# A hybrid decoder layer on eight cores: the tiles of the first stage in another order, the norm two blocks ahead, and the places of the third stage laid by length

### What is the reference?

```python
h = layer_norm(x) * (1 + scale) + shift            # adaLN, from c
proj = h @ w_in                                    # 1024 -> 8192
q_a, k_a, v_a, z_a, x_m, z_m, o_m, g_a, g_m = split(proj)

# branch A: q (12 heads of 128), k and v (4 heads), rotary, three dilated windows
q, k = rope(q_a) * 128 ** -0.5, rope(k_a)
outs, lses = zip(*[dilated_window_attention(q[g], k, v, dil, n) for g in range(3)])
o_att = sum(softmax(lses) * outs)                  # the "merge"
y_att = (o_att * silu(z_a)) @ w_pa

# branch B: conv, silu, an mLSTM in chunks of 128 tokens with a running state
xc = silu(causal_conv(x_m))
hm = mlstm_chunkwise(xc @ w_qm, xc @ w_km, x_m @ w_vm, gates)
hm = layer_norm(sigmoid(o_m) * hm) * mh_norm_w + skip_m * xc
y_m = (hm * silu(z_m)) @ w_pm

out = (sigmoid(g_a) * y_att + sigmoid(g_m) * y_m) @ w_out
y = layer_norm(2 ** 0.25 * x + gate * out) * ln_g + ln_b
```

### Which lines change?

It leaves the work as it is and alters its order. In the first stage the blocks after the first lay their tiles in another order (one value tile behind each two pairs or so), the norm of block a+2 is made at the end of block a (GpSimd's part behind its seventh pair), and turns, angle tables, statistics and loads of x move with it. In the third stage the four merges of a block are all in its first chunk, with the weights made in the chunk before; "ogt" goes to the head of the next block's first chunk; "pa" tiles stand between the "hnt" turns; "gm" leads "pm" by three tiles instead of two; dense tiles are dealt out by a COST and a SHARE instead of by their number; ACT's part of "y" is parted from that of DVE and GpSimd ("yg"). Hunks that only rename lists or follow the new order are left out.

```diff
@@ -382,12 +382,24 @@
 
-    A_ITEMS = [("k", 0), ("v", 0), ("k", 1), ("v", 1), ("q", 0), ("v", 2), ("q", 1), ("v", 3), ("q", 2), ("q", 3), ("q", 4), ("q", 5)]
-    PAIRS = [it for it in A_ITEMS if it[0] != "v"]
-    A_TILES = [(kind, n, f) for kind, n in A_ITEMS for f in ((0,) if kind == "v" else (0, 1))]
+    A_FIRST = [("k", 0), ("v", 0), ("k", 1), ("v", 1), ("q", 0), ("v", 2), ("q", 1), ("v", 3), ("q", 2), ("q", 3), ("q", 4), ("q", 5)]
+    A_LATER = [("k", 0), ("q", 0), ("v", 0), ("k", 1), ("q", 1), ("v", 1), ("q", 2), ("q", 3), ("v", 2), ("q", 4), ("q", 5), ("v", 3)]
+
+
+    TURNS = [{7: 0, 9: 1, 10: 2, 11: 3}, {3: 0, 5: 1, 7: 2, 9: 3}, {1: 0, 3: 1, 5: 2, 7: 3}]
+
+    def items(a):
+
+        return A_LATER if a else A_FIRST
+
+    def pairs(a):
+        return [it for it in items(a) if it[0] != "v"]
+
+    def tiles(a):
+        return [(kind, n, f) for kind, n in items(a) for f in ((0,) if kind == "v" else (0, 1))]
 
     def a_bank(a, kind, n, f):
-        return (a * len(A_TILES) + A_TILES.index((kind, n, f))) % 6
+        return (a * 20 + tiles(a).index((kind, n, f))) % 6
 
...
@@ -448,7 +460,11 @@
 
-        return [("gm", b, 0), ("gm", b, 1)] + [pl_ for j in range(6) for pl_ in (("pm", b, j), ("gm", b, j + 2))] + [("pm", b, 6), ("pm", b, 7)]
+        return [("gm", b, 0), ("gm", b, 1), ("gm", b, 2)] + [pl_ for j in range(5) for pl_ in (("pm", b, j), ("gm", b, j + 3))] + [("pm", b, 5), ("pm", b, 6), ("pm", b, 7)]
+
+
+    COST = {"hnt": 1, "pa": 4, "gm": 8, "pm": 8, "out": 8}
+    SHARE = {"in": 1, "S": 2, "st0": 3, "st1": 3, "st2": 3, "st3": 2, "num0": 3, "num1": 2, "q": 1}
 
...
@@ -456,55 +472,65 @@
         elif t == 1 and 1 <= it <= NBLK:
-            dense = [("hnt", b, j) for j in range(8)] + [("ogt", b, k) for k in range(4)] + [("pa", b, j) for j in range(4)] + GM_PM(b)[0:2]
-        elif t >= 2 and 1 <= it <= NBLK:
-            dense = [("pa", b, j) for j in range(4, 8)] + GM_PM(b)[2:8] if t == 2 else GM_PM(b)[8:16]
+            dense = [pl_ for j in range(4) for pl_ in (("hnt", b, 2 * j), ("pa", b, j), ("hnt", b, 2 * j + 1))] + GM_PM(b)[0:3]
+        elif t == 2 and 1 <= it <= NBLK:
+            dense = [("pa", b, j) for j in range(4, 8)] + GM_PM(b)[3:9]
+        elif t == 3 and 1 <= it <= NBLK:
+            dense = GM_PM(b)[9:16]
         chunk = []
         if it < NBLK:
-            c = 4 * a + t
             chunk = [("in", a, t)] if t or it else []
             chunk += [("q", a, i) for i in range(8)] if t == 0 else []
             chunk += [("in", a, t)] if t + it == 0 else []
             chunk += [("cb", a, t, 0), ("S", a, t), ("cb", a, t, 1), ("st", a, t, 0), ("cb", a, t, 2), ("st", a, t, 1),
-                     ("cb", a, t, 3), ("st", a, t, 2), ("st", a, t, 3), ("num", a, t, 0), ("num", a, t, 1)]
-        places = []
-
-        done = 0
+                      ("cb", a, t, 3), ("st", a, t, 2), ("st", a, t, 3), ("num", a, t, 0), ("num", a, t, 1)]
+        places = [("ogt", b, k) for k in range(4)] if t == 0 and 1 <= it <= NBLK else []
+
+        share = [SHARE.get(c_[0] + str(c_[-1]), SHARE.get(c_[0], 0)) for c_ in chunk]
+        total = sum(COST[d_[0]] for d_ in dense)
+        taken = 0
         for i, c_ in enumerate(chunk):
             places.append(c_)
-            upto = (i + 1) * len(dense) // len(chunk)
-            places += dense[done:upto]
-            done = upto
-        places += dense[done:]
-
-        late = []
-        if it < NBLK and t > 0:
-            late.append(("hn", a, t - 1))
+            while dense and taken + COST[dense[0][0]] / 2 <= total * sum(share[:i + 1]) / sum(share):
+                taken += COST[dense[0][0]]
+                places.append(dense.pop(0))
+        places += dense
+
+        def behind(mark, *new):
+            at = [i for i, p_ in enumerate(places) if mark in (p_[0], p_[0] + str(p_[-1]))] or [len(places) - 1]
+            places[at[-1] + 1:at[-1] + 1] = new
+
+
+        if it < NBLK and t:
+            behind("hnt7" if t == 1 and it else "S", ("hn", a, t - 1))
         if 1 <= it <= NBLK and t == 0:
-            late.append(("hn", b, 3))
+            behind("q3" if it < NBLK else "ogt3", ("hn", b, 3))
         if it >= 2 and 1 <= t < 3:
-            late += [("y", it - 2, 2 * t - 2), ("y", it - 2, 2 * t - 1)]
-        at = 1
-        for l_ in late:
-            while at < len(places) and places[at][0] not in ("q", "S", "st", "pa", "pm") or ("hnt", b, 7) in places[at:]:
-                at += 1
-            places.insert(min(at + 1, len(places)), l_)
-            at += 3
-        if it < NBLK:
-            mid = places.index(("st", a, t, 2))
-            if t == 0:
-                places.insert(mid, ("wf", a))
-                places.append(("wg", a))
-            elif t < 3:
-                places.insert(mid, ("merge", a, 2 * t - 2))
-                places.append(("merge", a, 2 * t - 1))
+            for k in (2 * t - 2, 2 * t - 1):
+                behind("num1" if it < NBLK else "none", ("yg", it - 2, k))
+            behind("in" if it < NBLK else ("hnt0" if t == 1 else "pa4"), ("y", it - 2, 2 * t - 2), ("y", it - 2, 2 * t - 1))
+
+        if it == 0 and t == 0:
+            behind("st2", ("wf", 0))
+            behind("num1", ("wg", 0))
+        elif it == 0 and t < 3:
+            behind("st2", ("merge", 0, 2 * t - 2))
+            behind("num1", ("merge", 0, 2 * t - 1))
+        elif it < NBLK and t == 0:
+            behind("q3", ("merge", a, 0))
+            behind("S", ("merge", a, 1))
+            behind("st2", ("merge", a, 2))
+            behind("num1", ("merge", a, 3))
+        if it + 1 < NBLK and t == 3:
+            behind("st3", ("wf", a + 1))
+            behind("num1", ("wg", a + 1))
 
         begin = []
         if it < NBLK:
             begin += ([("S", ("ld", "chunk", a, t + 1))] if it + t else []) if t < 3 else [("S", ("ld", "chunk", a + 1, 0))]
-            begin += {0: [], 1: [], 2: [("S", ("ld", "xc", a + 1, 0)), ("cb3", ("ld", "zm", a, 0))], 3: [("cb2", ("ld", "ga", a, 0)), ("num0", ("ld", "att", a + 1, 0))]}[t]
+            begin += {0: [], 1: [], 2: [("S", ("ld", "xc", a + 1, 0)), ("cb3", ("ld", "zm", a, 0)), ("num1", ("ld", "att", a + 1, 0))], 3: [("cb2", ("ld", "ga", a, 0))]}[t]
         if 1 <= it <= NBLK:
-            begin += {0: [("cb3", ("ld", "hT", b, 0))], 1: [], 2: [("num0", ("ld", "x", b, 0)), ("num1", ("ld", "x", b, 1))], 3: [("S", ("ld", "x", b, 2)), ("st0", ("ld", "x", b, 3))]}[t]
+            begin += {0: [("cb3", ("ld", "hT", b, 0))], 1: [], 2: [("num0", ("ld", "x", b, 0)), ("num1", ("ld", "x", b, 1))], 3: [("num0", ("ld", "x", b, 2)), ("num1", ("ld", "x", b, 3))]}[t]
         for behind, load in begin:
...
@@ -625,10 +651,10 @@
             sp.dma_start(out=hT_d[a], in_=hT[a % 2][:].rearrange("p k n -> p (k n)")).then_inc(*d_hst[a % 2].inc(a))
-            for i, (kind, n) in enumerate(A_ITEMS):
-                if i == 4 and a + 2 < NBLK:
+            for i, (kind, n) in enumerate(items(a)):
+                if (a == 0 and i == 6) or (a and i == 0 and 2 < a + 2 < NBLK):
                     load_x(a + 2)
-                if i == 6 and a == 0:
+                if i == 7 and a == 0:
                     for g in range(2):
...
@@ -826,6 +852,8 @@
                     rows_in(1)
+                if pi == 6 and a and a + 2 < NBLK:
+                    rows_in(a + 2)
             if 4 <= a < 6:
...
@@ -937,7 +965,7 @@
                 rstd(mv3[:, :, 1], mv3[:, :, 0], rs3[:], nm3[:], g_ry, b)
-            elif kind == "y":
+            elif kind == "yg":
                 _, b, k = place
...
@@ -1317,8 +1346,8 @@
         for a in range(NBLK):
-            turns = {3: 0, 5: 1, 7: 2, 9: 3} if a else {7: 0, 9: 1, 10: 2, 11: 3}
-            for i, (kind, n) in enumerate(A_ITEMS):
+            turns = TURNS[min(a, 2)]
+            for i, (kind, n) in enumerate(items(a)):
                 if kind == "v":
...
@@ -1326,14 +1355,19 @@
                 if a + 1 < NBLK:
-                    if i == (1 if a else 5):
-                        norm(a + 1)
+                    if a == 0 and i == 5:
+                        norm(1)
+                    if a == 1 and i == 0:
+                        norm(2)
                     if i in turns:
                         turned_x(a + 1, turns[i])
-                    if i == (8 if a else 11):
+                    if i == 4:
                         table(a + 1, "sin")
+                    if i == 8:
+                        table(a + 1, "cos")
                     if i == 11:
-                        table(a + 1, "cos")
+                        if a and a + 2 < NBLK:
+                            norm(a + 2)
             if a == 3:
...
@@ -1633,9 +1667,10 @@
                     stats(1, 2 * pi - 1)
-                if a + 2 < NBLK and pi >= 6:
-                    stats(a + 2, 2 * pi - 12)
-                    stats(a + 2, 2 * pi - 11)
+                first = 4 if a else 6
+                if a + 2 < NBLK and first <= pi < first + 2:
```

(39 more changed lines are left out.)

### What did one profiled run look like?

How to read it: one execution, slowest core, us unless ns; L and a number is a source line. 1 busy time by engine, 2 the same in 40 slices (tenths; PEclk the granted TensorE clock), 3 DMA queues, 4 the chain that set the end, 5 groups by cost and what they waited for, 6 DMA issues and landing times.

```text
span 2136.2 us, 29094 instructions; the slowest of 8 cores (2112.5 to 2136.2 us)
## 1 busy us (share of the span) xinstructions
PE 1732.5 (81%) x9528; PEld 889.0 (42%) x9695; DVE 1302.7 (61%) x3098; ACT 1013.0 (47%) x2152; POOL 947.3 (44%) x991
## 2 busy tenths in 40 slices
PE   5479599788699999999999768777777777687775
PEld 2134264343355555555555434333433333333332
DVE  2557667765466766766656655656656565747554
ACT  1132212223477878877777554444434353534321
POOL 1256455675111211213313158392928283745643
PEclk9889879998899999999999768888898989888888
DMA  9765532657765465464445455556463637362733
GB/s 241 156 221 172 185 118 89 161 145 168 153 164 151 152 174 152 154 166 137 147 123 157 156 153 159 184 169 206 142 224 124 232 119 257 92 235 91 234 119 118
DMA packets 262311, 347.28 MB, mean 163 GB/s; under 512 B 71568, under 2 KB 225296, under 8 KB 250896
## 3 DMA queue, kind: packets, MB, share of 16 engines
q1 hardware_dynamic: 161888, 244.91, 35.9%
q10 hardware_dynamic: 79984, 80.05, 12.1%
q0 software_dynamic: 20288, 20.45, 6.7%
HBM read 258.43 MB, written 108.40 MB: 172 GB/s over the span
## 4 chain that ended last, share of the span: by engine, by line
PE 38%; POOL 15%; DMA 13%; issue 12%; DVE 11%; ACT 7%; SPq 2%; ACTq 2%; POOLq 0%; DVEq 0%
PE ps L65 36%; POOL qr L83 6%; DMA o_d<-orow 5%; DMA y<-xr 3%; POOL m L83 3%; SPq L113 2%; DMA WA<-w_in 2%; DVE bn L104 2%; PE ps L68 2%; ACT e L71 2%; ACTq L113 1%; DVE Cst L89 1%; POOL yminT L83 1%; DMA wada<-w_ada 1%; POOL xr L83 1%
## 5 line engine op out<-in xcount | busy, mean ns | idle before, releaser
L65 PE MATMUL ps<-hB,W 128*128 128x512 bf16 x1480 | 362.7, 384 | 9.0 <-issue 6.0
L83 POOL TENSOR_TENSOR qr<-rt,rt 128x512 bf16<-128x512 f32 x128 | 242.9, 1930 | 195.6 <-DVE rt L83 189.1
L65 PE MATMUL ps<-hT,WA 128*128 128x512 bf16 x998 | 239.2, 395 | 35.3 <-DVE rt L83 19.4
L71 ACT ACTIVATE Pb<-sm,orow 128x256 bf16<-128x256 f32 (+1 forms) x384 | 181.5, 473 | 104.0 <-DVE orow L92 103.7
L65 PEld LDWEIGHTS ps<-hB,W 128*128 128x128 bf16 x1536 | 144.5, 99 | 152.6 <-issue 17.9
L86 POOL TENSOR_SCALAR ob<-tnh 128x512 bf16<-128x512 f32 x128 | 100.7, 787 | 232.9 <-ACT tnh L71 216.9
L65 PE MATMUL ps<-W,hB 128*128 128x512 bf16 x744 | 179.3, 380 | 1.4 <-issue 0.2
L65 PEld LDWEIGHTS ps<-hT,WA 128*128 128x128 bf16 x1024 | 102.0, 101 | 161.3 <-issue 25.8
L89 DVE SCALAR_TENSOR_TENSOR cacc<-xm,convw,cacc 128x512 f32<-128x512 bf16 x192 | 159.8, 833 | 6.8
L92 DVE CUSTOM_DVE_ANT_0 sm<-ps,masks 128x256 f32<-128x256 f32 (+1 forms) x384 | 128.3, 390 | 55.2 <-DMA o_d<-orow 40.2
L89 DVE SCALAR_TENSOR_TENSOR Cst<-Cst,gx,ps 128x257 f32<-128x257 f32 x256 | 111.1, 475 | 83.0 <-ACT Cb L71 48.2
(11 more groups left out here) (176 smaller groups left out, 3505.4 us busy)
## 6 DMA issues: line engine op xcount, KB each, us to landing
wr<-wbf_d SPq DMA_DIRECT2D x56, 1024.0 KB, 7.6
xt<-x SPq DMA_DIRECT2D x32, 512.0 KB, 7.3
xr<-x ACTq DMA_DIRECT2D x32, 512.0 KB, 8.0
y<-xr SPq DMA_DIRECT2D x32, 512.0 KB, 8.7
o_d<-orow SPq DMA_DIRECT2D x96, 132.0 KB, 3.3
q_d<-qr SPq DMA_DIRECT2D x96, 128.0 KB, 1.8
orr<-o_d ACTq DMA_DIRECT2D x21, 528.0 KB, 12.2
W<-w_in POOLq DMA_DIRECT2D x9, 1024.0 KB, 28.2
```

The costliest lines, as they stand in the source:

```text
L65: return self.real.matmul(*a, **k) if self.real is not None else Nothing()
L71: return self.real.activation(*a, **k) if self.real is not None else Nothing()
L83: return self.real.tensor_tensor(*a) if self.real is not None else Nothing()
```

### How fast was the old version?

| | |
|---|---|
| measured, three runs | 2157.88 us median (2148.7 to 2316.42) |
| the profiled execution | 2137.99 us, span of its slowest core 2136.2 us |
| first stage, about | from 85 to 525 us |
| third stage, about | from 1450 us to the end |
| TensorE busy, whole span | 1732.5 us, 81% |
| DVE, ACT, GpSimd busy | 1302.7, 1013.0, 947.3 us |
| GpSimd, rotary sum of a half pair (qr) | 1.93 us each, 128 of them |
| GpSimd, one merge in the chain that ended last (1744.27 to 1752.18 and on, 1758.89 to 1765.93) | 7 to 8 us |

### What did the forecast say?

The prediction took TensorE to set the pace in both changed stages, though idle in part of each. From 2158 us it took 35 for the first stage and 37 for the third: 2086 us, 8 times in 10 between 2040 and 2130.

### Did it help?

The edit saved 2.5% of the run time.

The changed kernel takes 2103.1 us (median of four runs, 2087.0 to 2230.91), beside 2153.29 us of the kernel before in the same measurements. The ratio is 0.9749, with a 95% interval of 0.9698 to 0.9799. It is faster by about 54 us. In some runs a die had a lower granted clock and a longer time (2116.19 and 2230.91 us are such runs); the ratio leaves them out.

What follows compares the result with a forecast made beforehand.

Steps and rivals of the forecast that it cites:

- First stage, 35 us: First stage: 37 us from fewer TensorE waits; with first blocks added and waits that turn into others taken off, 35 us.
- all of TensorE's waits for the normed rows: First stage, 170 to 525 us: making the norm a block earlier removes the whole 22.9 us wait for xn.
- half of those for the rotary products: First stage, 170 to 525 us: a value tile after every second pair removes half of the 28.9 us wait on DVE.
- Third stage, 37 us: Third stage: 49 of 107 us of TensorE waits go, half given back; 24 us in 4.7 iterations, 37 us over seven.
- The pa tiles between the turns: Third stage, turns of hn: these tiles cover half of TensorE's 27.5 us wait for DVE between 1500 and 2040 us.
- given back half of its 49 us: Third stage: GpSimd's four merges, 7 to 8 us each, delay the work behind them; 24 us of 49 stay.
- the wait for ogT goes: Third stage, 1500 to 2040 us: ogT is turned a chunk or more after its merge, so its 12.9 us wait goes.
- The waits for Cst and hg: Third stage, 1500 to 2040 us: third gm tile in front and laying by length take a third of 27.0 and 17.3 us.
- the wait for e on ACT: Third stage, 1500 to 2040 us: third gm tile in front and laying by length take a third of this 22.4 us wait.

### Why was the prediction right in size, and wrong in several steps?

The forecast was 2086 us in a range of 2040 to 2130; the kernel takes 2103.1 us. The sum of 72 us was made of 35 for the first stage and 37 for the third; measured are some 54.

**The main cause of the measured outcome is that GpSimd's attention merges left the second and third chunk of every block but the first.** With the merges, their weights and the load of their rows put back and everything else left changed, the kernel's ratio to the one before is 0.9947 instead of 0.9749, and the third stage takes 947.1 us instead of 908.4 (945.5 before the change). In those chunks GpSimd also does the products for the turns, y and the sums of the gated branches; in the kernel before it was busy there for 57.58 of 63 us, with 7 us for each merge, and in the first chunk it stood idle for 29 us in one piece. The gain needs the laying of the tiles by their length as well: with the tiles dealt out by number and the merges moved, the third stage takes 928.9 us, 20.5 more. The two shares add up to more than the 37 us, so they depend on each other; the kernel with the merges put back is laid by length too and gains nothing in that stage. The first stage is worth 1%: with its part of the change alone the ratio is 0.9904.

**First stage, 35 us: the right mechanism, sized too large; 23 us on average.** The step said that all of TensorE's waits for the normed rows and half of those for the rotary products would go. In the steady blocks the first went by half and the second nearly whole: over two blocks of core 0 (336 to 435 us before, 311 to 396 after) they fell from 15.9 and 6.2 us to 7.6 and 0.8, and the two blocks take 85 us where they took 99. What missed is that the step took the mean of one core over 355 us and carried it to the first blocks of all cores. From 100 to 300 us the two waits together fell by 14 to 20 us on cores 0, 2 and 4, but stayed within 5 us or rose by 11 on the other five. Core 3 waited 21.0 us for the rotary products and 12.7 for the normed rows there before, and after:

```profile
PE ps L65 <- DVE rt L83: 30.6, 10, 15.9
PE ps L68 <- ACT xn L71: 13.9, 2, 9.6
```

Cores 0, 2, 4 and 6 start the second stage 32 to 44 us earlier than before, about as much as was booked, and the other four only 6 to 17; before, it was the first four that were late (497 to 505 against 484 to 494 us). Block 0 keeps its order, and the next blocks have other work between the tiles (the gate row, the scaled output weights), but that is so on all cores; why only some of them gained there stays open.

**Third stage, 37 us: the size was right, in part by luck, and the way to it partly wrong.** The forecast took 24 us for 4.7 iterations and carried it to seven. The five middle iterations gained 36 us by themselves, where its rate gives some 26; the start up to the second block's turns lost 28 us and the end won 30, and neither was in the sum. That these two cancel is luck. The steps:

- The pa tiles between the turns were to cover half of TensorE's wait there. That missed: over the whole third stage the wait rose from 54.3 to 103.6 us (slowest cores). What stands in these turns is not the exchange of banks but GpSimd's queue: the fourth merge, then the norm's rows for the output, then y on ACT, and only then ACT's part of the turns. That is 11.7 us in an iteration. With that merge behind the last output tile the wait fell to 75.1 us and the stage from 908.4 to 885.6 us. The prediction had named this cost and given back half of its 49 us for it, 37 us over seven iterations; the waits there grew by 49 us.
- That the wait for ogT goes held: 19.2 us in the third stage before, none after. The waits for Cst and hg, of which a third was booked, fell by 46% and 34% (from 49.9 and 29.8 to 26.9 and 19.7 us). Of the wait for e on ACT a third was booked too: it fell by a quarter, from 33.5 to 25.6 us, and is now met at other matmuls. A wait for the load of the weights wr, not in the sum, came in: 19.8 us on the slowest core, 5.1 on core 4.
- The start was not in the sum at all. The rows of block 1 can be loaded only once block 0 is merged, ACT's queue stands at that load (20.44 us without work, and TensorE 14.44 us behind it), and four merges then fill a chunk that has no dense tiles. The first product behind the turns came 113 us after the second stage instead of 91. With block 1 merged and loaded as before it comes after 90 to 93 us, and the third stage takes 892.4 us. The other end paid it back: the last period fell from 98-100 to 75-78 us, and with the merges put back it is 97 to 100 us again.

**The waits alone were the wrong thing to count.** Five middle iterations of core 0, with 2320 matmuls in both, before and after (us, busy time of PE, PEld, DVE, ACT and POOL, then granted clock, DMA share, GB/s):

```profile
1380.00:1943.00 563.00, 435.70 (x2320) 215.14 (x2320) 346.89 (x845) 242.54 (x426) 329.42 (x320) 0.85 0.53 178
```

```profile
1362.00:1877.00 515.00, 392.64 (x2320) 205.62 (x2320) 332.16 (x847) 244.27 (x427) 330.02 (x320) 0.91 0.59 194
```

Of the 48 us that they gained, TensorE's idle time gave 5 (127.3 to 122.4) and its busy time 43, for the same matmuls. An estimate, if the busy time goes with the clock: 0.85 to 0.91 is worth 435.70 x (1 - 0.85 / 0.91) = 29 us of these; where the rest comes from isn't shown. On core 1, one of those that gained less, the same five iterations took 564 and 543 us:

```profile
1369.00:1933.00 564.00, 436.29 (x2322) 216.04 (x2323) 347.92 (x845) 242.94 (x426) 327.93 (x321) 0.85 0.55 178
```

```profile
1376.00:1919.00 543.00, 403.66 (x2323) 210.04 (x2322) 331.81 (x846) 244.44 (x426) 329.79 (x321) 0.89 0.56 184
```

There the idle time rose by 12 us (127.7 to 139.3) and the busy time fell by 33. So on both cores the gain is in the busy time.

**The slowest core gained less than the mean.** The mean span fell by 61 us and the slowest by 48. Before, the slowest was 12 us above the mean, after, 25; that is the rest of the difference to the forecast, beside the first stage. The section on the hardware says what the lag of these cores goes with.

### What carries over to other kernels?

Before tiles are laid more finely, count the work of each helper engine by chunk, not by stage: here the one that was 55% busy over the stage was full around two chunks of four and idle in another, and with its four merges of 7 us back in those two, finer laying and the other moves gained nothing. When work is moved to the front of a queue, read what then stands behind it on every engine that goes through the same list, and look at the first and the last iteration by themselves. Price a change of order by busy time, clock and idle time of equal numbers of matmuls, not by the waits alone, and on more than one core: the first stage's forecast, read from one core, held for four cores and missed on the other four.

### What did the runs show of the hardware?

**The clock was low where the waits lay, and lowest in the run of short ones.** One iteration of core 0 shows it. In the kernel before, the turns of hn are a run of waits of up to 1.2 us, and the granted clock of core 0 falls there, to 0.59 in 21 us (near the 1.2 GHz level), while it is 0.92 over the rest of the iteration; in the changed kernel the same iteration has 0.93 in its first 84 us and 0.71 in the 21 with the long wait:

```profile
1606.00:1627.00 21.00, 13.07 (x66) 6.44 (x65) 14.76 (x22) 12.45 (x20) 18.91 (x15) 0.59 0.09 26
1627.00:1718.00 91.00, 72.64 (x399) 36.09 (x400) 55.14 (x149) 36.05 (x66) 46.91 (x51) 0.92 0.64 215
```

```profile
1571.00:1655.00 84.00, 73.05 (x414) 37.56 (x412) 59.59 (x148) 42.18 (x76) 55.94 (x50) 0.93 0.70 220
1655.00:1676.00 21.00, 9.47 (x58) 5.10 (x59) 8.93 (x25) 7.46 (x12) 11.16 (x16) 0.71 0.24 75
```

The Trainium skill's page "TensorE: Matmul & The Clock Gate", section "What's actually happening", says that the throttled state is the default and activity releases it. By that rule, the traces agree in so far as both stretches with the lower clock are those where TensorE was busy for the least of the time (62% and 45%). Between these two, though, the one with less work has the higher clock; it has its waiting mostly in one piece. That this is the reason rests on one pair of stretches and isn't shown, nor is how much of the gain the clock made by itself.

**One core of each pair lags, and by more with the merges in the first chunk.** In the profiled execution of the changed kernel cores 0, 2, 4 and 6 have spans of 2038 to 2051 us and 1, 3, 5 and 7 of 2077 to 2088. With the fourth merge moved it is cores 1, 2, 5 and 6 that are slow (2057 to 2060 against 2021 to 2026). In both, every pair (0 and 1, 2 and 3, and so on) has one of each kind, and the slow one is late from the first stage on (477 to 485 us against 461 to 470 at the second stage in the changed kernel). The gap between the two cores of a pair is 4 to 24 us, 15 in the middle, in the kernel before, and as small (17 in the middle) with the first stage of the change alone and with the merges put back. In the changed kernel and the three with merges in the first chunk and another edit it is mostly 31 to 48 us, 37 to 40 in the middle. So the first stage makes some 15 us of the lag, and what more there is goes with the place of the merges. Which core of a pair lags changes from run to run. Between 1376 and 1877 us of the changed kernel core 1 waits 14.6 us for the loads of the weights wr and core 0 6.0 us, and the loads come in bursts of over 300 GB/s (383 in one stretch of 7 us on core 0):

```profile
1606.00:1613.00 7.00, 2.86 (x19) 2.14 (x20) 3.19 (x6) 3.52 (x7) 6.59 (x6) 0.73 1.05 383
```

The Trainium skill's page "HBM Reference", section "Specifications (TRN2)", says that the two cores of a domain share its bandwidth. The pattern by pairs agrees with that, but no run here had one core of a pair alone, so the cause of the lag stays open. In the profiled execution the two cores of a pair end 37 to 42 us apart, as much as the whole third stage gained on average.

**Issuing a load takes time on the engine that issues it.** On core 3 of the changed kernel ACT's queue needed 5.52 us for the three loads of attention rows and 3.33 us for the fourth, and its next operation came after 10.69 us without work, TensorE having waited 6.32 us for it. The same four loads took 2.3 us in the first iteration and up to 9.1 in others; what makes the difference isn't shown.

```profile
1638.72 5.52 ACTq L113 DMA_DIRECT2D orr<-o_d  x3
1644.27 3.33 ACTq L113 DMA_DIRECT2D zac<-za_d  x1
1647.71 0.60 ACT L71 ACTIVATE e<-ps 128x512 f32<-128x512 f32 x1 [10.69 <-issue]
```
